# Five early weight slots, a step of its own for the diagonal, and one unit moved, in an eight-core streaming encoder block

### Which function is being tuned?

```python
h = rms_norm(x, norm_in)
a_in, a_gate, q, k, v, r_gate, g_a, g_b = split(h @ w_in)     # 1024 -> 10240
ya = (pool_mixer(a_in, w_pool, pool_scale) * silu(a_gate)) @ w_a
yb = (retention(rotary(q), rotary(k), v) * silu(r_gate)) @ w_b  # 4 heads, chunks of 64
merged = sigmoid(g_A) * ya + sigmoid(g_B) * yb
out = rms_norm(x + merged @ w_o, norm_out)
```

### Which lines change?

Five rooms of on-chip memory, 4 KB per partition each, that stand empty until a step of the pooled stage writes them, become raw slots until then. The order of turns among slots is now 0, 1, four early ones, 4, the fifth early one, 2, 3, so that the slots that first hold x come last; an early slot takes no load whose reader stands behind the step that needs its room. The writer of each room (window 0 and 1, pool 0, a_in 0, a_gate 0) first waits for its last content to be used. The two copies that form the diagonal are a step "diag" ahead of the query block's first units instead of the beginning of "spread" behind them. In gated output (g_b 0), unit 1 moves from before values 6 to behind values 7 and joins unit 2, ahead of the first turn (yb_turn 0), and the rounding of the identity moves from the first o_sq step to behind that turn's copy.

```diff
@@ -124,7 +124,7 @@
     ("wk", 1, 0), ("rope", 0, 0), ("keys", 1, 0, 0), ("wk", 1, 1), ("own", 0), ("own", 1), ("ahead", 3), ("stat", 9),
-    ("stat", 8), ("rope", 0, 1), ("keys", 1, 1, 0), block("q", 0), ("spread", 0), ("stat", 6), ("q_rope", 0),
+    ("stat", 8), ("rope", 0, 1), ("keys", 1, 1, 0), ("diag", 0), block("q", 0), ("spread", 0), ("stat", 6), ("q_rope", 0),
     block("q", 1), ("stat", 5), ("keys", 1, 0, 1), ("q_turn", 0), ("q_rope", 1), ("q_turn", 1), ("keys", 1, 1, 1),
@@ -144,8 +144,8 @@
     block("values", 4), block("sum_x", 5), block("sum_x", 6), block("sum_x", 7), block("values", 5),
-    block("g_b", 0, 1, 2), block("values", 6), ("ahead", 3), ("o_sq", 0), ("o_sq", 1), ("o_sq", 2), ("o_norm", 0),
-    block("values", 7, 0, 1), ("o_sq", 3), block("values", 7, 1, 2), ("o_norm", 1), block("g_b", 0, 2, 3),
+    block("values", 6), ("ahead", 3), ("o_sq", 0), ("o_sq", 1), ("o_sq", 2), ("o_norm", 0),
+    block("values", 7, 0, 1), ("o_sq", 3), block("values", 7, 1, 2), ("o_norm", 1), block("g_b", 0, 1, 3),
     ("yb_turn", 0), ("o_norm", 2), block("g_b", 0, 3, 4), block("g_b", 1, 0, 2), ("yb_turn", 1), ("yb_turn", 2),
@@ -196,16 +196,25 @@
-    loads = []
-    for step in WORK:
+    loads, read_at = [], []
+    by_number = {u: which for which, u in UNITS.items()}
+    for at, step in enumerate(WORK):
         if step[0] == "wk":
...
             loads.append(step)
-    return loads
-LOADS = load_order()
+        while len(read_at) < len(loads):
+            name = by_number[step[1]][0] if step[0] == "unit" else ""
+            read_at.append(last_step(*by_number[step[1]][:2]) if name in WHOLE else at)
+    return loads, read_at
+def last_step(name, i):
+    return max(at for at, step in enumerate(WORK) if step[:2] == (name, i))
+LOADS, READ_AT = load_order()
 LOAD_AT = {entry: n for n, entry in enumerate(LOADS)}
@@ -217,11 +226,21 @@
+EARLY_RAW = (("a_gate", ("a_gate", 0)), ("sums_b", ("window", 1)), ("p_rows", ("a_in", 0)), ("hp", ("pool", 0)),
+             ("sums_a", ("window", 0)))
+EARLY_SLOT = {name: RAW + n for n, (name, _) in enumerate(EARLY_RAW)}
+CLOSES = {EARLY_SLOT[name]: last_step(*step) for name, step in EARLY_RAW}
+X_RAW = 2
 def raw_slots():
-    turn_, slots, uses, opened, total = list(range(RAW)), [], [], {}, RAW
+    early = list(EARLY_SLOT.values())
+    turn_, slots, uses, opened = [0, 1] + early[:4] + [4] + early[4:] + [2, 3], [], [], {}
+    total = len(turn_)
     count = {}
-    for entry in LOADS:
+    for entry, read in zip(LOADS, READ_AT):
+        turn_ = [s for s in turn_ if s not in CLOSES or read < CLOSES[s]]
         for room, n, joins in MORE_RAW:
@@ -237,6 +256,10 @@
 RAW_SLOT, RAW_USE, RAW_ROOM, ALL_RAW = raw_slots()
+EARLY_LAST = {name: max(n for n, s in enumerate(RAW_SLOT) if s == EARLY_SLOT[name])
+              for name in EARLY_SLOT if EARLY_SLOT[name] in RAW_SLOT}
@@ -308,7 +331,7 @@
         diag, rs_row = at("diag", [ROW], F32, s_room), at("rs_row", [ROW], F32, s_room + K)
-        ones, table_row = (at(n, [P], F32, s_room + where) for n, where in (("ones", 2 * K), ("table_row", 7 * K)))
+        ones, table_row = (at(n, [P], F32, s_room + where) for n, where in (("ones", 2 * K), ("table_row", 2 * K + 512)))
         first_wk = at("first_wk", [DK], F32, s_room + 4 * K)
@@ -359,7 +382,10 @@
-        raw = [w_raw[:, r, :] for r in range(RAW)]
+        early = {name: at(f"raw_{name}", [UNIT], F32, where) for name, where in (
+            ("a_gate", gate_room), ("sums_b", gate_room + 12 * K), ("p_rows", pool_room + 12 * K),
+            ("hp", pool_room + 8 * K), ("sums_a", s_room + 4 * K))}
+        raw = [w_raw[:, r, :] for r in range(RAW)] + [early[name][:] for name, _ in EARLY_RAW]
         raw += [raw_pooled[:, r, :] for r in range(4)] + [raw_keys[:, r, :] for r in range(4)]
@@ -465,6 +491,24 @@
+        def wait_consumed(engine, n):
+            kind = LOADS[n]
+            if kind[0] == "unit":
+                if kind[1] in SPLIT_NO:
+                    engine.wait_ge(w_lo_s, SPLIT_NO[kind[1]] + 1)
+                else:
+                    engine.wait_ge(unit_done, kind[1] + 1)
+            elif kind[0] == "wk":
+                engine.wait_ge(wk_lo_s, wk_split(kind[1], kind[2]))
+            else:
+                engine.wait_ge(x_sq, STATS.index(kind[1]) + 1)
+        def wait_room(engine, name):
+            if name in EARLY_LAST:
+                wait_consumed(engine, EARLY_LAST[name])
         block_ = ctx.enter_context(nc.Block())
@@ -474,17 +518,15 @@
                 if r in newest:
-                    old = LOADS[newest[r]]
-                    if old[0] == "unit":
-                        if old[1] in SPLIT_NO:
-                            sp.wait_ge(w_lo_s, SPLIT_NO[old[1]] + 1)
-                        else:
-                            sp.wait_ge(unit_done, old[1] + 1)
-                    elif old[0] == "wk":
-                        sp.wait_ge(wk_lo_s, wk_split(old[1], old[2]))
-                    else:
-                        sp.wait_ge(x_sq, STATS.index(old[1]) + 1)
+                    wait_consumed(sp, newest[r])
+                elif r in (X_RAW, X_RAW + 1):
+                    sp.wait_ge(own_n_s, OWN_ORDER.index(r - X_RAW) + 1)
+                    sp.wait_ge(x_lo_s, 4)
+                    if r == X_RAW:
+                        sp.wait_ge(first_tile_s, 1)
+                elif r == EARLY_SLOT["sums_a"]:
+                    sp.wait_ge(first_tile_s, 1)
                 elif RAW_ROOM.get(r) == "pooled":
@@ -521,12 +563,6 @@
                     sp.dma_start(trig_k[:, :, 0:HALF], trig_keys[:, :, 0:HALF]).then_inc(trig_k_in, 16)
-                if n in (2, 3):
-                    sp.wait_ge(own_n_s, OWN_ORDER.index(n - 2) + 1)
-                    sp.wait_ge(x_lo_s, 4)
-                    if n == 2:
-                        sp.wait_ge(first_tile_s, 1)
                 if n == LOAD_AT["wk", 1, 1] + 1:
@@ -910,12 +946,13 @@
                     squares(i)
-                elif name == "spread":
+                elif name == "diag":
                     act.wait_ge(x_rs_s, 1)
...
                              ident.rearrange("p (g t) -> p g t", g=PARTS), rs[:, s:s + 1]).then_inc(diag_s, 1)
+                elif name == "spread":
                     b, _ = turn_use("spread", 0)
@@ -926,6 +963,8 @@
                     act.wait_ge(unit_done, done("a_in", i))
+                    if i == 0:
+                        wait_room(act, "p_rows")
                     copy(p_rows[:, i * GROUP:(i + 1) * GROUP], proj[b][:, 0:GROUP]).then_inc(proj_free[b], 1)
@@ -934,6 +973,8 @@
                 elif name in ("a_gate", "r_gate") and step[3] == BLOCK_UNITS[name]:
+                    if (name, i) == ("a_gate", 0):
+                        wait_room(act, "a_gate")
                     gate(name, i, a_gate if name == "a_gate" else r_gate).then_inc(gate_sig, 1)
@@ -959,9 +1000,6 @@
                 elif name == "o_sq":
-                    if i == 0:
-                        act.wait_ge(keys_done, 4 * HEADS)
-                        copy(ident_r[:], ident).then_inc(ident_s, 1)
                     act.wait_ge(unit_done, done("values", KT - 1, i // 2 + 1))
@@ -973,6 +1011,9 @@
                     copy(yb_hi[:, 4 * i:4 * i + 4, :].rearrange("p c n -> p (c n)"), turn[b][:]).then_inc(yb_hi_s, 1)
+                    if i == 0:
+                        act.wait_ge(keys_done, 4 * HEADS)
+                        copy(ident_r[:], ident).then_inc(ident_s, 1)
                 elif name == "m_turn":
@@ -1145,6 +1186,8 @@
+                if g < 2:
+                    wait_room(dve, "sums_b" if g else "sums_a")
                 if g == 1:
@@ -1156,6 +1199,8 @@
                     dve.wait_ge(hp_s, g)
+                else:
+                    wait_room(dve, "hp")
                 if g > 1:
...
```

### What did one profiled run look like?

One profiled execution on the slowest core, in us unless ns is written; L12 is line 12 of the kernel. 1 busy time (PEld: TensorE's weight loads), 2 busy tenths in 40 slices (PEclk: granted clock), 3 DMA queues, 4 the chain that ended last, 5 costly groups with the idle time before them and its releaser, 6 DMA issues.

```text
span 311.5 us, 4713 instructions; the slowest of 8 cores (307.8 to 311.5 us)
## 1 busy us (share of the span) xinstructions
PE 295.8 (95%) x1440; PEld 248.0 (80%) x1440; DVE 227.0 (73%) x246; ACT 175.9 (56%) x255; POOL 10.2 (3%) x22
## 2 busy tenths in 40 slices
PE   7779998979999999999999999999999998999992
PEld 6368886869888888888888889889998986888881
DVE  0287697599698315997539979996698557899992
ACT  2396266555501614537227838875577468894842
POOL 0000010000001200000000000000000003000000
PEclk9799999999999999999999999999999999999999
DMA  6998859988379395199983997799999998889501
GB/s 148 305 309 214 271 173 307 281 274 274 117 233 297 120 340 173 35 279 301 341 317 107 292 315 255 285 279 320 336 335 342 335 313 250 294 248 301 206 0 67
DMA packets 22487, 77.80 MB, mean 250 GB/s; under 512 B 2496, under 2 KB 3008, under 8 KB 22464
## 3 DMA queue, kind: packets, MB, share of 16 engines
q1 hardware_dynamic: 21568, 74.50, 74.9%
q10 hardware_dynamic: 576, 1.84, 2.1%
q0 software_dynamic: 320, 1.18, 1.3%
HBM read 76.98 MB, written 0.52 MB: 249 GB/s over the span
## 4 chain that ended last, share of the span: by engine, by line
PE 81%; DMA 6%; ACT 4%; issue 3%; DVE 3%; SPq 1%; POOL 0%; POOLq 0%; ACTq 0%; DVEq 0%
PE pair L544 10%; PE pair L545 10%; PE pair L546 10%; PE proj L544 10%; PE proj L546 10%; PE proj L545 10%; PE turn L721 4%; PE proj L632 4%; DMA w_raw<-in_head 4%; PE turn L545 3%; PE turn L546 3%; PE turn L544 3%; DMA w_raw<-in_wstream 3%; PE turn L705 2%; DVE ring_lo L1047 1%
## 5 line engine op out<-in xcount | busy, mean ns | idle before, releaser
L1047 DVE TENSOR_TENSOR ring_lo<-w_raw,ring_hi 128x1024 fp32r<-128x1024 f32 x46 | 55.5, 1222 | 25.0 <-ACT ring_hi L819 24.0
L819 ACT ACTIVATE ring_hi<-w_raw 128x1024 fp32r<-128x1024 f32 x46 | 48.2, 1058 | 33.6 <-PE proj L546 16.5
L544 PE MATMUL pair<-x_hl,wk_hi 128*128 128x512 f32 x126 | 50.1, 398 | 2.5 <-DVE x_hl L1050 2.5
L545 PE MATMUL pair<-x_hl,wk_hi 128*128 128x512 f32 x126 | 49.1, 389 | 0.0
L546 PE MATMUL pair<-x_hl,wk_lo 128*128 128x512 f32 x126 | 49.1, 389 | 0.0
L544 PE MATMUL proj<-ring_hi,own_hi 128*128 128x512 f32 x90 | 36.0, 400 | 0.0
L546 PE MATMUL proj<-ring_hi,own_lo 128*128 128x512 f32 x90 | 35.1, 390 | 0.0
L545 PE MATMUL proj<-ring_lo,own_hi 128*128 128x512 f32 x90 | 35.0, 389 | 0.0
L1047 DVE TENSOR_TENSOR ring_lo<-raw_pooled,ring_hi 128x1024 fp32r<-128x1024 f32 x25 | 29.7, 1221 | 3.6 <-ACT ring_hi L819 3.3
L819 ACT ACTIVATE ring_hi<-raw_pooled 128x1024 fp32r<-128x1024 f32 x25 | 25.6, 1054 | 11.1 <-PE proj L546 10.1
L544 PEld LDWEIGHTS pair<-x_hl,wk_hi 128*128 128x128 f32 x126 | 23.6, 188 | 10.0 <-issue 5.3
(11 more groups left out here) (178 smaller groups left out, 564.6 us busy)
## 6 DMA issues: line engine op xcount, KB each, us to landing
w_raw<-in_wstream SPq DMA_DIRECT2D x71, 512.0 KB, 7.1
raw_pooled<-in_wstream SPq DMA_DIRECT2D x29, 512.0 KB, 9.7
raw_keys<-in_wstream SPq DMA_DIRECT2D x12, 512.0 KB, 11.2
w_raw<-in_x_rows SPq DMA_DIRECT2D x10, 512.0 KB, 5.3
x_raw<-in_head ACTq DMA_DIRECT2D x3, 512.0 KB, 9.2
x_raw<-in_head SPq DMA_DIRECT2D x3, 512.0 KB, 14.1
raw_pooled<-in_x_cols SPq DMA_DIRECT2D x3, 512.0 KB, 5.1
raw_keys<-in_x_cols SPq DMA_DIRECT2D x3, 512.0 KB, 9.8
```

Source lines behind the costliest of these rows:

```text
L544: nc.tensor.matmul(dst, a_hi, b_hi, start=first, stop=False)
L545: nc.tensor.matmul(dst, a_hi, b_lo, start=False, stop=False)
L819: return nc.scalar.activation(dst, src, ACT.Copy, scale=scale)
L1047: return nc.vector.tensor_tensor(dst, src, hi.bitcast(F32), ALU.subtract)
```

### How fast was the old version?

| | before |
|---|---|
| time, median of 3 runs | 314.45 us (313.61 to 334.75) |
| profiled execution: time | 313.09 us |
| profiled execution: span of the slowest core | 311.5 us |
| spans of the 8 cores | 307.8 to 311.5 us |
| TensorE matmul busy | 295.8 us (95%) |
| VectorE busy | 227.0 us (73%) |
| ScalarE busy | 175.9 us (56%) |
| moved by DMA | 77.80 MB, mean 250 GB/s |

### What was expected?

TensorE was taken as the bound, with 3.95 us of gaps on the slowest core; 3.2 us were counted on, as some of the query chain stays: 314.45 - 3.2 = 311.3 us, range 309.0 to 314.3 us.

### Faster or slower?

Change in run time: -0.63%.

| | before | after |
|---|---|---|
| median time | 314.16 us | 311.69 us |
| ratio, with 95% interval | | 0.9937 [0.9911, 0.9963] |
| profiled execution: time | 313.09 us | 311.39 us |
| span of the slowest core | 311.5 us (core 4) | 309.6 us (core 0) |
| spans of the 8 cores | 307.8 to 311.5 us | 306.8 to 309.6 us |

A forecast was written before the change was run, and what follows sets the result against it.

The forecast's parts named there:

- The bound: TensorE bounds where the change acts; no matmul gets shorter, so its gaps on the slowest core, 3.95 us, are the stock.
- Late weights and the wait for q_n: Between 20 and 75 us: loads start earlier, a 7.88 us load leaves the chain, the 1.7 us q_n wait mostly goes.
- Room for three to four loads: Between 20 and 48 us DMA engines are only 0.77 busy, leaving room for about 1.8 MB, loads of 0.5 MB.
- The wait for the diagonal: Diag step goes ahead of four splits on ScalarE, so TensorE's 0.9 us wait for the diagonal goes.
- The wait for r_gate: Near 260 us, in gated output: six more matmuls between the last values and the first turn cover the 1.0 us wait.
- Added waits that cost nothing: The waits added by the change fall on loads long used; ScalarE and VectorE do the same work.
- The way to end slower: In the head: 1 MB of early loads gets ahead of its last piece, costing 3.5 us; 316.5 us, no chance of its own.

### Why was the prediction right where it was, and where it was off?

It gave 311.3 us, 309.0 to 314.3 us, and 0.92 for a change within 2%. Measured were 311.69 us and a ratio of 0.9937 [0.9911, 0.9963]. The sum was too large: 3.2 us counted, about 2.0 us gained. Its rows were those of core 4, the slowest one before; there the gap of TensorE between 20 and 300 us fell by 2.60 us (4.15 to 1.55) and the span by 2.7 us. The rest of the difference is that the slowest core after is another, core 0, whose gap fell by only 0.96 us (2.96 to 2.00).

- **The bound.** That the change could only draw on TensorE's short gaps holds. Matmul busy time stayed at 296 us, and the mean gap between 20 and 300 us fell from 2.66 to 1.42 us, which is nearly the 1.4 us by which the mean core's span fell.
- **Late weights and the wait for q_n (1.7 us).** Right in cause, and in size for core 4; of the other cores three had waited 0.7 to 0.8 us and four not at all. The prediction took q_n's producer to stand behind late splits on VectorE, and it does. The first load of a weight unit behind the head is issued at 9.46 us instead of 20.78 us, a weight load of 7.88 us that was on the chain of waits has left it, and no core waits for q_n any more. In the 24 core traces of kernels without early slots the gap between 48 and 75 us ranges from 0.52 to 3.98 us; in the 40 with early slots it is 0.52 to 0.57 us. With the early slots alone the kernel took 0.9971 [0.9949, 0.9993] of the time. In its trace the mean gap of this stretch is 0.77 us smaller than before (1.29 to 0.52), near the 0.9 us by which the time fell; that the latest cores count for more, as the time is that of the slowest, was not separated.
- **Room for three to four loads.** The DMA engines have room between 20 and 48 us (0.77 busy before, 1.00 after), but filling it isn't what pays: with two early slots they stayed 11 to 20% free there, and the gap behind was 0.52 us all the same (ratio 0.9966 [0.9936, 0.9996]). What counts is that the loads are issued early enough. Whether the slots added do that, or that the slots which first hold x come last in the turn, was not separated.
- **The wait for the diagonal (0.9 us).** This step failed: the prediction had it go because the diagonal is formed ahead of four splits. About 0.4 us of it came from a late load and went with the early slots, which leave 0.52 us on every core. The diag step takes these away, and a wait of 0.57 us for the next ring_lo, the low part of a weight unit, stands in its place, as that split is behind rotation and q_n on VectorE and starts 0.60 us after q_n with the step and without it. Alone the step gave 1.0024 [0.9999, 1.0049]; the full change without it gave 0.9919 [0.9889, 0.9949]. The diag step is worth nothing. The prediction took a wait seen for time to be won, and did not ask what the next matmuls wait for.
- **The wait for r_gate (1.0 us).** It goes whole, as predicted, but a new wait of 0.2 us for r_gate stands before a later turn on every core, so 0.84 us is gained. Alone this part gave 0.9972 [0.9941, 1.0004]. The prediction named the six matmuls that cover the wait, and they are one part of the cause. The other part is on ScalarE: the squares that lead to r_gate stand behind one split and one copy less (1.14 us). By an estimate from the timelines neither alone would have won more than 0.2 us; no run separates them.
- **Added waits that cost nothing.** Not quite. In the pooled stage (75 to 140 us) the mean gap is 0.18 to 0.39 us in the five kernels with early slots, up to 1.19 us on a core, a wait for a load, against 0.10 to 0.20 us and at most 0.37 us in the three without. In the full change it costs the mean core 0.29 us, against 1.56 us won in the other two stretches; no run isolates its cause.
- **The way to end slower**, early loads delaying the head: it did not come. The last head load on the chain took 10.95 us, 11.11 us before, and TensorE's mean idle time in the first 20 us was 5.7 us, 6.2 us before.

The main cause of the measured outcome: two gaps of TensorE became smaller, each by about 0.3% of the time. The early slots take the late loads out of the query stage (0.9971 alone), and the unit moved in gated output takes away 0.84 us on every core (0.9972 alone); their product, 0.9943, is the full change's 0.9937 within its interval. The diag step adds nothing.

The Trainium skill, "Perfetto Trace Analysis", section Optimization Strategy, says that the same gap repeating for a stretch on the engine that should be full can mean that memory for the next tile ran out. Here the loads that waited for slots showed otherwise: as single waits in one stretch, whose sum differed from core to core (0.52 to 2.63 us before). The gap that was the same on all cores (1.05 us) came from the order of the work.

### What carries over to other kernels?

Compare a gap over all cores before pricing it: here the one that differed from core to core came from loads that arrived just in time, and more lead on them made it 0.5 to 0.6 us everywhere; the one that was equal on every core came from the order of the work. A sum read from the slowest core alone counts more than the time can fall, since another core is the slowest next. Before counting a wait as gain, look for the operand that the next instruction needs and at what it stands behind: here a second operand came no sooner, and its 0.57 us wait took the place of 0.52 us. A part of a change that is worth nothing hides behind the others, so each should be run alone.

### What did the runs show of the hardware?

A late load can cost more than its wait. In the execution with only the unit and the identity in gated output moved, core 2 was the slowest, with a span of 313.9 us. It waited 1.7 us for the diagonal and 2.3 us for q_n, and its granted clock then fell. Window view, the clock in the third column from the right:

```profile
68.00:70.00 2.00, 0.28 (x3) 0.31 (x4) 1.55 (x4) 0.10 (x1) 0.00 (x0) 1.00 0.82 264
70.00:72.00 2.00, 2.00 (x9) 1.59 (x8) 2.00 (x2) 1.55 (x4) 0.00 (x0) 0.64 1.04 424
72.00:74.00 2.00, 2.00 (x6) 1.59 (x5) 1.90 (x2) 2.00 (x5) 0.00 (x0) 0.51 0.44 131
74.00:76.00 2.00, 2.00 (x10) 1.62 (x10) 1.79 (x4) 2.00 (x5) 0.00 (x0) 1.00 0.92 322
```

TensorE's timeline there:

```profile
69.72 0.63 PE L705 MATMUL turn<-const,q_n 128*128 128x128 f32 x4 [2.32 <-DVE q_n L1125]
...
71.17 0.63 PE L544 MATMUL pair<-x_hl,wk_hi 128*128 128x512 f32 x1
71.59 0.63 PE L545 MATMUL pair<-x_hl,wk_hi 128*128 128x512 f32 x1
```

Matmuls that start every 0.23 us at the full clock start every 0.42 to 0.43 us: the clock is at about half, 1.2 GHz, from about 70.5 to 73.7 us. By an estimate from these rows, 3.2 us at half the clock, some 1.6 us are lost on top of the wait. Core 6 with the diag step alone shows the same after its 3.6 us wait (granted clock 0.54 and 0.61 from 62 to 66 us). It is not a matter of the wait's length alone: core 3 of the same execution as core 2 above waited 2.8 us for q_n in one piece and kept a granted clock of 1.00. The Trainium skill, "TensorE: Matmul & The Clock Gate", Part 1, gives 1.2 and 2.4 GHz as the clock's two states and has the lower one follow idle time; the rows of core 2 agree with both.
